# Retention outputs: the reciprocal root as a power on GpSimd, and the normalisation as scale and bias on ScalarE

### What is the reference?

```python
def head_group_norm(t, g):
    mu = jnp.mean(t, axis=-1, keepdims=True)
    var = jnp.mean(jnp.square(t - mu), axis=-1, keepdims=True)
    return (t - mu) * lax.rsqrt(var + NORM_EPS) * g.astype(jnp.float32)
...
    inner = jnp.einsum('nbhij,nbhjv->nbhiv', jnp.einsum('nbhid,nbhjd->nbhij', qc, kc) * decay, vc)

    def step(R, xs):
        q_c, k_c, v_c = xs
        o = jnp.einsum('bhik,bhkv->bhiv', q_c * xi[..., None], R)
        R = g_chunk * R + jnp.einsum('bhjk,bhjv->bhkv', k_c * zeta[..., None], v_c)
        return R, o
...
    r_f = retention_chunkwise(rq, rk, rv, lg[0])
    r_b = to_bwd(retention_chunkwise(to_bwd(rq), to_bwd(rk), to_bwd(rv), lg[1]))
    o_ret = head_group_norm(r_f + r_b, ret_norm_g) * jax.nn.silu(rg.reshape(b, tl, N_HEADS_RET, HEAD_DIM))
```

### What was edited?

In the output loop the reciprocal root of the variance was made on ACT as exp(-0.5 ln(var + eps)), and DVE then computed (of - mean) * root for each of four groups. After the change DVE adds eps to the mean square and keeps the negative mean, POOL raises the variance to -0.5 and multiplies the negative mean with the result, and ACT computes root * of + bias with four activations of `Identity`. ACT's second copy of a state (`act_S1b`) now stands ahead of its wait for the root. On POOL the power stands behind the rotated queries and ahead of the next decayed keys.

```diff
--- before.py
+++ after.py
@@ -318,6 +318,7 @@
         esE = contextlib.ExitStack()
         cs_sb = SB(esE, "cs_sb", [128, NCH, 128], BF16)
         lgc = SB(esE, "lgc", [128, 8], F32)
+        mhalf = SB(esE, "mhalf", [128, 4], F32)[:]
         Dsum = SB(esE, "Dsum", [128, 4, 128], F32)
         arow = SB(esE, "arow", [128, 2, 4, 128], F32)
         kds = SB(esE, "kds", [128, 2, 2, 2, 2], F32)
@@ -1548,16 +1549,16 @@
                     o0 = (outs[n] - OWN0) * 128
                     act.copy(yT[:, 4 + 2 * p:6 + 2 * p, o0:o0 + 256].rearrange("p h (j x) -> p j h x", x=128),
                              bank16(7)[:, 0:512].rearrange("p (j h x) -> p j h x", j=2, h=2)).then_inc(*r_yT.up((p, n)))
+                n = i - 1
+                if 0 <= n < NO and outs[n] - 1 >= OWN0:
+                    act_S1b(act, p, n, outs[n] - 1)
                 n = i - 2
                 if 0 <= n < NO:
                     st = rst[n % 2]
-                    act.wait_ge(*r_var.at(p, n))
-                    act.activation(st[:, 3, :], st[:, 1, :], AF.Ln, bias=EPS).then_inc(*r_rs.up(("ln", p, n)))
-                    act.wait_ge(*r_rs.at("ln", p, n))
-                    act.activation(st[:, 3, :], st[:, 3, :], AF.Exp, scale=-0.5).then_inc(*r_rs.up((p, n)))
-                n = i - 1
-                if 0 <= n < NO and outs[n] - 1 >= OWN0:
-                    act_S1b(act, p, n, outs[n] - 1)
+                    act.wait_ge(*r_rs.at(p, n))
+                    for g in range(4):
+                        m = act.activation(of[n % 2][:, g, :], of[n % 2][:, g, :], AF.Identity, bias=st[:, 2, g:g + 1], scale=st[:, 3, g:g + 1])
+                    m.then_inc(*r_xn.up((p, n)))
                 if p and i >= NO:
                     act_norm(act, i - NO)
                     if i > NO:
@@ -2038,18 +2039,12 @@
                 n = i - 2
                 if 0 <= n < NO:
                     dve.wait_ge(*r_sum.at(p, n))
-                    dve.tensor_scalar(st[:, 0, :], st[:, 0, :], 1.0 / HD, None, ALU.mult).then_inc(*r_var.up(("mean", p, n)))
+                    dve.tensor_scalar(st[:, 1, :], st[:, 1, :], 1.0 / HD, EPS, ALU.mult, ALU.add)
+                    dve.tensor_scalar(st[:, 0, :], st[:, 0, :], -1.0 / HD, None, ALU.mult).then_inc(*r_var.up(("mean", p, n)))
                     dve.wait_ge(*r_var.at("mean", p, n))
                     dve.tensor_tensor(st[:, 2, :], st[:, 0, :], st[:, 0, :], ALU.mult).then_inc(*r_var.up(("m2", p, n)))
                     dve.wait_ge(*r_var.at("m2", p, n))
-                    dve.scalar_tensor_tensor(st[:, 1, :], st[:, 1, :], 1.0 / HD, st[:, 2, :], ALU.mult, ALU.subtract).then_inc(*r_var.up((p, n)))
-                n = i - 2
-                if 0 <= n < NO:
-                    st = rst[n % 2]
-                    dve.wait_ge(*r_rs.at(p, n))
-                    for g in range(4):
-                        m = dve.tensor_scalar(of[n % 2][:, g, :], of[n % 2][:, g, :], st[:, 0, g:g + 1], st[:, 3, g:g + 1], ALU.subtract, ALU.mult)
-                    m.then_inc(*r_xn.up((p, n)))
+                    dve.tensor_tensor(st[:, 1, :], st[:, 1, :], st[:, 2, :], ALU.subtract).then_inc(*r_var.up((p, n)))
                 if p and 0 <= i < 4:
                     if i == 0:
                         dve.wait_ge(*r_v.at(1, NS - 1))
@@ -2137,6 +2132,7 @@
                 pool.dma_start(cs_sb[:, c0:c0 + G, :], cs[:, c0:c0 + G, :]).then_inc(*d_cs.dma("all"))
             pool.dma_start(rwq[:, :, 0:256], wv[:, :, 2064:2320]).then_inc(*d_rwq.dma())
             pool.dma_start(rwq[:, :, 256:512], wv[:, :, 3600:3856]).then_inc(*d_rwq.dma(0))
+            pool.memset(mhalf, -0.5).then_inc(*r_rs.up("mhalf"))
             for p in range(2):
                 pool_sums(pool, p)
                 pool_outs(pool, p)
@@ -2287,9 +2283,15 @@
                     r = rts[i % 2]
                     pool.tensor_tensor(qtok[:, :, :, 0:64], r[:, 0], r[:, 1], ALU.subtract)
                     pool.tensor_tensor(qtok[:, :, :, 64:128], r[:, 2], r[:, 3], ALU.add).then_inc(*r_qt.up((p, i)))
+                n = i - 2
+                if 0 <= n < NO:
+                    st = rst[n % 2]
+                    pool.wait_ge(*r_var.at(p, n))
+                    pool.tensor_tensor(st[:, 3, :], st[:, 1, :], mhalf, ALU.pow).then_inc(*r_rs.up(("pow", p, n)))
+                    pool.wait_ge(*r_rs.at("pow", p, n))
+                    pool.tensor_tensor(st[:, 2, :], st[:, 0, :], st[:, 3, :], ALU.mult).then_inc(*r_rs.up((p, n)))
                 if i + 1 < NO:
                     pool_decayed(pool, p, i + 1)
-                n = i - 2
                 if 0 <= n < NO:
                     if n >= 1:
                         pool.wait_ge(*r_yp.at(p, n - 1))
```

### What did one profiled run look like?

How to read it: one execution, slowest core, us unless ns; L and a number is a source line. 1 busy time by engine, 2 the same in 40 slices (tenths; PEclk the granted TensorE clock), 3 DMA queues, 4 the chain that set the end, 5 groups by cost and what they waited for, 6 DMA issues and landing times. The chain is left out here.

```text
span 1811.7 us, 35658 instructions; the slowest of 8 cores (1793.7 to 1811.7 us)
## 1 busy us (share of the span) xinstructions
PE 1597.3 (88%) x14174; PEld 1007.8 (56%) x14174; DVE 1012.5 (56%) x2653; ACT 885.8 (49%) x2265; POOL 565.9 (31%) x766
## 2 busy tenths in 40 slices
PE   6448999999999999899984986976888999999998
PEld 1444567666766676555653965964443444444443
DVE  0442367887788778866773576588444232233212
ACT  1753456777677767754464264256432243233211
POOL 0011243344335432421234675676111021011110
PEclk9558999999999999999986997998999999999999
DMA  9660100100010000123405011233799499597691
GB/s 285 213 140 1 18 2 8 13 8 2 8 13 8 2 2 8 48 95 100 132 28 75 1 25 24 94 71 47 167 202 199 118 120 130 120 120 108 97 121 47
DMA packets 156628, 136.66 MB, mean 75 GB/s; under 512 B 22320, under 2 KB 139824, under 8 KB 156464
## 3 DMA queue, kind: packets, MB, share of 16 engines
q0 software_dynamic: 118816, 55.68, 25.8%
q1 hardware_dynamic: 37648, 78.70, 13.1%
HBM read 181.65 MB, written 8.39 MB: 105 GB/s over the span
## 5 line engine op out<-in xcount | busy, mean ns | idle before, releaser
L137 DVE CAST_PREDICATED yT<-lm,bank 128x256 bf16<-128x256 uint8 (+1 forms) x728 | 281.1, 408 | 125.1 <-PE bank L106 121.4
L106 PE MATMUL bank<-yT,hT 128*128 128x512 bf16 x1408 | 313.5, 384 | 14.3 <-DMA hT<-w_fi 12.6
L106 PEld LDWEIGHTS bank<-yT,hT 128*128 128x128 bf16 x1408 | 138.1, 99 | 183.1 <-issue 24.5
L115 ACT CAST Xs<-bank 128x256 bf16<-128x256 f32 x624 | 206.4, 377 | 45.9 <-PE bank L106 42.9
L146 POOL DMA_DIRECT2D hT<-w_fi x88 | 78.1, 892 | 407.9 <-PE bank L106 407.9
L106 PE MATMUL bank<-hT,wqk 128*128 128x512 bf16 (+2 forms) x736 | 203.1, 367 | 1.2 <-ACT Lrow L115 1.2
L106 PEld LDWEIGHTS bank<-yT,Xs 128*128 128x128 bf16 x1248 | 103.3, 97 | 134.6 <-ACT Xs L115 86.3
L106 PE MATMUL bank<-yT,Xs 128*128 128x64 bf16 x1248 | 155.7, 196 | 20.0 <-ACT Xs L115 17.0
L112 ACT ACTIVATE sg<-bank 128x512 bf16<-128x512 f32 x88 | 52.5, 597 | 230.9 <-PE bank L106 230.7
L106 PE MATMUL bank<-yT,Mn 128*128 128x128 bf16 x1248 | 157.7, 223 | 8.6 <-DVE yT L137 1.3
L121 POOL TENSOR_TENSOR Ks<-ktg,neG 128x256 bf16<-128x256 bf16 x104 | 63.9, 614 | 313.0 <-DVE ktg L118 308.2
(11 more groups left out here) (253 smaller groups left out, 3374.4 us busy)
## 6 DMA issues: line engine op xcount, KB each, us to landing
hT<-w_fi POOLq DMA_DIRECT2D x88, 512.0 KB, 9.3
xt<-xs SPq DMA_DIRECT2D x34, 512.0 KB, 6.1
ob<-w_fo SPq DMA_DIRECT2D x22, 512.0 KB, 8.0
kT<-ada_w SPq DMA_DIRECT2D x8, 1024.0 KB, 5.2
vtok<-ada_w SPq DMA_DIRECT2D x8, 1024.0 KB, 5.3
out<-ob SPq DMA_DIRECT2D x16, 512.0 KB, 2.7
adw<-ada_w SPq DMA_DIRECT2D x2, 2048.0 KB, 13.5
yT<-ada_w SPq DMA_DIRECT2D x2, 2048.0 KB, 22.9
```

Of the source, the lines that this page charges most:

```text
L106: return self.carry(self.real.matmul(out, lhsT, rhs, start=start, stop=stop)) if self.real else Nothing()
L115: return self.carry(self.real.copy(out, in_)) if self.real else Nothing()
L137: return self.carry(self.real.copy_predicated(out, mask, data)) if self.real else Nothing()
```

### How long did it take before?

| | |
|---|---|
| time, median of 3 | 1811.76 us (1811.58 to 1814.01) |
| profiled execution, slowest core (span) | 1811.7 us |
| spans of the 8 cores | 1793.7 to 1811.7 us |
| output loop, first pair of heads | about 1050 to 1112 us |
| output loop, second pair of heads | about 1190 to 1265 us |
| ACT's root pair in the first loop starts at | 1079.48, 1087.17, 1094.86, 1101.74 us |
| ACT's root pair in the second loop starts at | 1216.62, 1225.27, 1242.25, 1250.55 us (one between is left out) |
| busy in 1050 to 1112 us (62 us) | PE 43.59, DVE 51.53, ACT 44.67, POOL 45.33 us |
| busy in 1190 to 1262 us (72 us) | PE 50.27, DVE 61.01, ACT 46.91, POOL 53.37 us |

### Did it help?

New time over old: 1.0075, so slower.

| | before | after |
|---|---|---|
| time, median | 1811.67 us (1810.47 to 1814.01, 4 runs) | 1826.46 us (1823.38 to 1828.77, 3 runs) |
| ratio to the kernel before | | 1.0075 (95% interval 1.0061 to 1.0089) |
| mean span of the 8 cores, profiled execution | 1801.7 us | 1815.2 us |
| ACT table loads in the trace | 74 | 52 |

The kernel became 0.75% slower, some 13.6 us (1811.67 x 0.0075; the medians differ by 14.8 us). The time left the range of the prediction at its upper end: slower was right, but the 3.3 us forecast are a quarter of the 13.6 us. All times are of fast runs; one more run of the kernel after, left out as such runs are, took 2006.94 us at granted clocks of 0.81 to 0.84 where the others had 0.94 to 0.95.

What follows compares the result with a forecast made beforehand. No engine was full; a new ring of waits between ACT and POOL was to bound the output loop. Losses 1.5 + 1.0 + 0 + 1.3 = 3.8 us, some 0.5 us perhaps hidden, gave about +3.3 us: 1815 us, range 1808 to 1822 us.

Steps and rivals of the forecast that it cites:

- the price of power and product: Output loop, POOL: two tiny operations put at 0.65 us in the ring, from twice the fixed part of a 128x128 operation.
- the second pair of heads: Second output loop: iterations already about 8.5 us, with POOL also issuing transfers, so no change expected.
- the ring: Output loop: ACT's copy, POOL's queries, power, product, ACT's normalisation, next copy; 7.99 us against 7.69 us before.
- The normalisation on ACT: Output loop, ACT: four 128x128 activations at 1.49 us plus 0.05 us before the next copy of outputs.
- The table loads: Output loop, ACT: both 1.28 us loads per iteration go, but removals don't shorten the loop one for one.
- The first pair: First output loop: five full iterations lose 0.3 us each, and the last, shorter before, about 1 us.
- Behind the loops: After the output loops: row norms load a table anew, 1.3 us more, of the whole sum some 0.5 us may hide.

### Why the prediction got the side right and the size wrong

The main cause of the loss: the change closes a ring of waits through two engines that issue in order, and puts into it a power on POOL that takes 1.02 us for four columns. ACT's copy of outputs, square and copy of queries lead to POOL's decayed queries (2.03 us); POOL makes these and the rotated queries (3.61 us), and behind them power and product (1.33 us); ACT's normalisation waits for these, and ACT's next copy stands behind the normalisation (1.55 us). The sum is 8.52 us, the period measured, against 7.69 us before. With the power replaced by a multiplication of the same operands (0.19 us) the period was 7.70 us and the kernel 0.18% slower than before in place of 0.75%. With the power left at 1.02 us but taken ahead of the rotated queries, and the variance made early enough for it, the period was 7.49 us and the ratio 1.0011 (0.9996 to 1.0026). So shortening the power or moving it each took back most of the loss: its length is paid because of its place. The new order needs the early variance. Without it the kernel was 0.84% slower, with periods of 7.76 us and 9.42 us: that order closes a ring through 24 projections on TensorE, which took 2.78 us at a granted clock of 1.00 and 4.45 us at 0.58. The early variance without the new order left the period at 8.51 us and the kernel 0.64% slower.

The step that failed is the price of power and product, put at 0.65 us where 1.33 us was measured, and with it the claim that the second pair of heads loses nothing and the missing term for the first loop's tail. The forecast had the ring right and said slower with a chance of 0.41 only.

- **The ring itself.** The prediction said that removals would not shorten the loop since such a ring closes, in this order and with a period of 7.99 us. The ring is there, link by link; its length was 8.52 us.
- **The term that was mis-sized: power and product.** It said 0.65 us, twice the fixed part of other POOL operations, as if a power were a multiplication. Measured 1.33 us from the start of the power to the start of ACT's normalisation. The product was 0.20 us and the power 1.01 us, where it had about 0.3 us for each. Powers of 1 to 96 columns, run by themselves, took about 0.35 us and 0.159 us for each column. No row before had a power, so the price could not be read off, and that should have widened the range on the slow side; at 1.0 us in place of 0.3 us the same sum gives about 8.7 us. With the multiplication in its place the kernel was 0.18% slower, 3.3 us of 1811.67 us, which is the forecast itself; in part that is luck, since the loops and the tail then lost 1.55, 0.6 and 1.1 us where the forecast had 2.5 us, nothing and 0.8 us behind the loops.
- **The normalisation on ACT.** It said 1.49 us for four activations plus 0.05 us; they were 1.65 us busy and 1.55 us up to the next copy. One of them took 479 ns (median). The Trainium skill, "ScalarE: Activation LUTs", section "What ACT_TABLE_LOAD costs", gives 186 ns plus 0.833 ns per column for an activation, and about 93 ns for each scale or bias that is read per row. By it, an estimate, 128 columns with both take 186 + 107 + 186 = 479 ns; the trace agrees.
- **The table loads.** It said that both loads of an iteration go. They went: 74 loads became 52, 28 us of ACT. It was right too that this gives nothing by itself: ACT's waits for POOL in the ring (3.43 us in each iteration) took their place.
- **The second pair of heads.** It said no change, since those iterations were near 8.5 us already. They lost 5.25 us. It had compared a ring without the transfers that POOL issues with a mean of iterations that had them. After the change two iterations without transfers took 8.52 us each (8.65 and 7.69 us before), the last one with transfers 9.65 us (8.30 us before). In two iterations the power took 2.0 us, which put 1 us more into the ring, while DVE multiplied the weights of the output projection:

```profile
1221.48 2.01 POOL L121 TENSOR_TENSOR rst<-rst,mhalf 128x4 f32<-128x4 f32 x1
...
1220.78 1.82 DVE L131 SCALAR_TENSOR_TENSOR rwk<-hT,csmf,g 128x1024 bf16<-128x1024 f32 x1
```

  DVE's operation ended at 1222.60 us, 0.9 us ahead of the power (1223.49 us). That fits a power that started only then, but no run tested it.

- **The first pair.** It said 0.3 us for five iterations and 1 us for the last, 2.5 us; measured 6.5 us, 0.83 us for each of four full iterations, 1.5 us where one had been at 7.40 us (the second of the eight copies to the third) and about 1.6 us at the end, where one had been at 6.93 us.
- **Behind the loops.** It said 1.3 us for one table load and nothing elsewhere. That load is there (1.28 us), and on core 6 the feed-forward block began 0.95 us later behind the last copy; how much of that is the load was not separated, and in the mean of the cores the time from the last copy to the end was 0.5 us less than before. The first loop's tail, where two more outputs go through power and normalisation with nothing to hide them, and the way to the second loop took 2.8 us more, and the prediction had no term for it. On core 6 the last transposed outputs of that loop were copied 15.68 us after its last copy of queries, against 13.55 us before, which is 2.1 of the 2.8 us. With the multiplication in place of the power the stretch was still 1.1 us longer than before.
- **What remains without the power's length.** With the multiplication the loops took 1.55 and 0.6 us more than before, and the kernel 0.18%. In the first loop these are the two iterations that had been shorter than 7.70 us (7.41 and 6.94 us). The rest was not taken apart further.

DVE's small operations are part of the picture. Two 128x4 operations took 1.69 us together in the changed kernel, where POOL multiplied bfloat16 queries, and 0.36 us where POOL stood idle (in the kernel with the normalisation back on DVE). In the kernel before, such a product ended at 1079.25 us, where POOL's multiplication of decayed keys ended at 1079.24 us. The Trainium skill, "SBUF — State Buffer", section "Who interferes with whom", says that a DVE instruction with two SBUF inputs and a GpSimd instruction that reads SBUF exclude each other, and that the one which comes second blocks. By that rule the lengths are waits; the trace agrees, and also in that reductions, which read one input, took 0.68 us beside either. It did not set the time here: the variance was still ready 0.6 us before POOL's power, and an early variance alone left the period at 8.51 us.

### What carries over to other kernels?

Before work moves to an engine that issues in order, write down the ring that its place closes, with everything that stands ahead of it in both engines' rows; the freed time of another engine (28 us of table loads and all of DVE's normalisation here) counts only outside that ring. A price for an operation that no row shows, such as a power, is a range and not a point, and when it lies on a ring the range is multiplied by the number of iterations. When an order is changed to test such a ring, look for the ring that the new order closes: moving the power up alone gained nothing, since the new ring went through TensorE and was paid at its lower clock in part of the iterations, and only with the variance moved as well did both loops return to their times of before.

### What was new of the hardware?

- A power on POOL (tensor with tensor, float32, 128 rows) took 0.55 us for 1 column, 0.99 for 4, 2.87 for 16, 10.51 for 64 and 15.66 for 96: 0.159 us per column and about 0.35 us besides, where the five multiplications of the same shapes took about 1.1 us together.
- The same power of 4 columns took 2.0 us while DVE multiplied 128x1024 float32 weights with a row constant and another tile.
- Four activations with scale and bias per row on float32 in SBUF took 1.65 us where DVE's four operations for the same work took 1.11 us.
- The same 24 projections on TensorE (128x256 each) took 2.78 us at a granted clock of 1.00 and 4.45 us at 0.58, two iterations of one loop on one core, after idle times of 2.21 and 1.98 us.
